# Retention keys by token: a DMA transpose of SBUF in place of TensorE transposes

## What was changed

Each head's whole `krT` (128 features x 1536 tokens, bf16) is turned into `kzf` (128 tokens x 12 chunks x 128 features) by one transposing DMA on the sync queue. It waits for the three key blocks and for the last `umm` planned so far, the last reader of `kzf`. ScalarE scales `kzf` into `kzb` in one instruction, and after it VectorE scales `kzf` in place. Both are planned behind the second gate block. `umm` waits for two new counters. The plan's items of `kz` and their banks are gone.

```diff
@@ rproj_gen: the plan
-        def kz(c6):
-            u = P.pool(RB, 1, 1)
-            P.kz[h, c6] = u
-            P.add("kz", h, c6, u)
-
-        kz(0)
-        yield 0.4
+        P.add("kz_trans", h, P.umm_last[0])
         ld = g_load[h]
         for i in range(6):
...
-            if i == 0:
-                kz(1)
-                yield 0.4
+            if i == 1:
+                P.add("kz_scale", h)
@@ TensorE
-    def kz(h, c6, u):
-        bank_free(u)
-        for c in range(6):
-            cc = 6 * c6 + c
-            ku = P.kr[h, cc // 4]
-            pe.wait_ge(S.adone[ku.b], ku.adone)
-            ins = tr(tp(u)[:, c * 128:(c + 1) * 128], T.krT[h % 2][:, cc * 128:(cc + 1) * 128], identb[:])
-        ins.then_inc(S.full[u.b], 1)
...
-            zu = P.kz[h, cc // 6]
-            if j == 0:
-                pe.wait_ge(S.vdone[zu.b], zu.vdone)
-            else:
-                pe.wait_ge(S.adone[zu.b], zu.adone)
+            pe.wait_ge((S.kzf, S.kzb)[j], h + 1)
@@ ScalarE
-    def kz(h, c6, u):
-        act.wait_ge(S.vdone[u.b], u.vdone)
-        A(T.kzb[:, 6 * c6:6 * c6 + 6, :], tp(u)[:, 0:768].rearrange("p (c d) -> p c d", c=6), AF.Identity,
-          scale=T.zt[:, 8 + h:9 + h]).then_inc(S.adone[u.b], 1)
+    def kz_scale(h):
+        act.wait_ge(S.k_tok, 16 * (h + 1))
+        A(T.kzb[:], T.kzf[:], AF.Identity, scale=T.zt[:, 8 + h:9 + h]).then_inc(S.kzb, 1)
@@ VectorE
-    def kz(h, c6, u):
-        bank_full(u)
-        TS(T.kzf[:, 6 * c6:6 * c6 + 6, :], tp(u)[:, 0:768].rearrange("p (c d) -> p c d", c=6), T.zt[:, h:h + 1], None, ALU.mult).then_inc(S.vdone[u.b], 1)
+    def kz_scale(h):
+        dve.wait_ge(S.kzb, h + 1)
+        TS(T.kzf[:], T.kzf[:], T.zt[:, h:h + 1], None, ALU.mult).then_inc(S.kzf, 1)
@@ the sync queue
+    def kz_trans(h, before):
+        sp.wait_ge(S.full[before.b], before.full)
+        for nb in range(3):
+            ku = P.kr[h, nb]
+            sp.wait_ge(S.adone[ku.b], ku.adone)
+        nc.sync.dma_start_transpose(out=T.kzf[:], in_=T.krT[h % 2][:]).then_inc(S.k_tok, 16)
```

More of the change, by code:

```diff
@@ L540, in make_plan @@
     nbo = [0]
-    P.kr, P.qr, P.kz, P.sg = {}, {}, {}, {}
+    P.kr, P.qr, P.sg = {}, {}, {}
+    P.umm_last = [P.ounit[P.nunits - 1][1]]
     P.ns = [0]
@@ L612, in rproj_time @@
     def rproj_time(h):
-        return 12 * 3.46 + 0.8 + (20.9 if h >= 2 else 0.0) + 0.9 * len(mod_after.get(h, ()))
+        return 12 * 3.46 + (20.9 if h >= 2 else 0.0) + 0.9 * len(mod_after.get(h, ()))
     held_last = []
@@ L621, in umm @@
             P.add("umm", h, c, c2, u)
+            P.umm_last[0] = u
             return u
@@ L1326, in pe_program @@
     does = dict(xtrans=xtrans, mod=mod, pmm=pmm, ztrans=ztrans, vpart=vpart, vtile=vtile, cktrans=cktrans, score=score, pv=pv, oout=oout,
-                rvmm=rvmm, rk=rk, rq=rq, rg=rg, kz=kz, umm=umm, rscore=rscore, head=head, rout=rout, mod_rows_out=mod_rows_out,
+                rvmm=rvmm, rk=rk, rq=rq, rg=rg, umm=umm, rscore=rscore, head=head, rout=rout, mod_rows_out=mod_rows_out,
                 gate=gate, ba=ba, br=br, oproj=oproj, h2trans=h2trans, ffg=ffg, ffu=ffu, down=down, dlast=dlast)
@@ L1588, in act_program @@
     does = dict(setup=setup, xnorm=xnorm, xtrans=xtrans, modulate=modulate, modulate_p=modulate_p, zfront=zfront, zrstd=zrstd,
-                vpart=vpart, vtile=vtile, exp=exp, decay=decay, rvout=rvout, ret0=ret0, rk=rk, rq=rq, kz=kz, rg=rg, state0=state0, lstep=lstep,
+                vpart=vpart, vtile=vtile, exp=exp, decay=decay, rvout=rvout, ret0=ret0, rk=rk, rq=rq, kz_scale=kz_scale, rg=rg, state0=state0, lstep=lstep,
                 pstep0=pstep0, gate=gate, oproj=oproj, h2trans=h2trans, h2mod=h2mod, ffg=ffg, devict=devict, dpart=dpart, ylast=ylast)
@@ L2035, in dve_program @@
                 zscale=zscale, ztrans=ztrans, vtile=vtile, cktrans=cktrans, nrm=nrm, oout=oout, rvout=rvout, rq=rq, build_dc=build_dc,
-                kz=kz, lstep=lstep, pstep0=pstep0, pstep1=pstep1, rscore=rscore, stats=stats, apply=apply, rout=rout,
+                kz_scale=kz_scale, lstep=lstep, pstep0=pstep0, pstep1=pstep1, rscore=rscore, stats=stats, apply=apply, rout=rout,
                 mod_rows=mod_rows, mod_rows_out=mod_rows_out, ba=ba, br=br, oproj=oproj, rstd2=rstd2, h2front=h2front,
@@ L2262, in end @@
             sp.wait_ge(S.yl_out[s], 32)
-    does = dict(setup=setup, xload=xload, tabs=tabs, zscale=zscale, vtile=vtile, rtab=rtab, oout=oout, ret0=ret0, states_out=states_out,
+    does = dict(setup=setup, xload=xload, tabs=tabs, zscale=zscale, vtile=vtile, rtab=rtab, oout=oout, ret0=ret0, kz_trans=kz_trans, states_out=states_out,
                 or_out=or_out, mod_rows_out=mod_rows_out, load_oa0=load_oa0, load_rest=load_rest, load_last=load_last, mT_out=mT_out,
@@ L2459, in build @@
         S.x1_in, S.x1_out, S.xnn, S.h2_act, S.h2_dve = sems("x1_in", 4), sems("x1_out", 4), sem("h2_normed"), sem("h2_act"), sem("h2_dve")
+        S.k_tok, S.kzf, S.kzb = sem("keys_by_token"), sem("key_scaled_fwd"), sem("key_scaled_bwd")
         S.yv, S.yv_act, S.fn, S.y_out, S.yl_out = sem("y_made"), sem("y_made_act"), sem("fn_mul"), sems("y_out", 4), sems("yl_out", 4)
```

## The computation

```python
def retention_dir(q, k, v, log_g, s0):
    # q, k (b,h,L,128), v (b,h,L,256); chunks of 128 tokens
    ...
    zeta = jnp.exp((RET_CHUNK - 1 - idx)[None, :] * log_g[:, None])        # (h,B)
    u = jnp.einsum('bhcjd,bhcje->cbhde', kc * zeta[None, :, None, :, None], vc)
    g_chunk = jnp.exp(RET_CHUNK * log_g)[None, :, None, None]

    def step(s, u_c):
        return g_chunk * s + u_c, s

    s_fin, s_prev = lax.scan(step, s0, u)
    ...
```

## Baseline

| what | before |
|---|---|
| time, median of 3 runs | 3494.64 us (3492.63 to 3640.57) |
| the profiled execution's own time | 3485.57 us |
| its span, slowest core | 3484.2 us |
| TensorE matmul busy | 3324.3 us (95%) |
| VectorE busy | 1071.8 us (31%) |
| ScalarE busy | 736.7 us (21%) |
| the retention heads | about 665 to 1300 us of the span |

### One profiled run, no edit

How to read it: one execution, slowest core, us unless ns; L and a number is a source line. 1 busy time by engine, 2 the same in 40 slices (tenths; PEclk the granted TensorE clock), 3 DMA queues, 4 the chain that set the end, 5 groups by cost and what they waited for, 6 DMA issues and landing times.

```text
span 3484.2 us, 52084 instructions; the slowest of 8 cores (3470.4 to 3484.2 us)
## 1 busy us (share of the span) xinstructions
PE 3324.3 (95%) x19749; PEld 1712.8 (49%) x19749; DVE 1071.8 (31%) x2662; ACT 736.7 (21%) x1590; POOL 183.1 (5%) x346
## 2 busy tenths in 40 slices
PE   1799999989999999999999999999999999999998
PEld 1345566646666644444444444444444444444444
DVE  1276553345555662111111462110121001300103
ACT  3245666522222220000000231100000000000002
POOL 0000000000000000000000000000000000000000
PEclk9899999999999999999999999999999999999999
DMA  9933211157777368422225949998899988999985
GB/s 205 185 71 66 42 41 44 32 99 143 142 136 143 80 134 199 79 58 61 58 58 112 260 154 189 189 169 152 151 188 194 171 155 154 162 218 172 170 145 133
DMA packets 86802, 462.89 MB, mean 133 GB/s; under 512 B 11232, under 2 KB 28576, under 8 KB 35232
## 3 DMA queue, kind: packets, MB, share of 16 engines
q0 software_dynamic: 51168, 348.15, 57.9%
q1 hardware_dynamic: 35392, 111.43, 9.2%
HBM read 759.66 MB, written 48.01 MB: 232 GB/s over the span
## 4 chain that ended last, share of the span: by engine, by line
PE 86%; DMA 7%; DVE 3%; issue 2%; ACT 1%; DVEq 0%; SPq 0%; ACTq 0%; POOLq 0%
PE pbk L1290 25%; PE pbk L1150 16%; PE pbk L1312 12%; PE pbk L1244 9%; PE pbk L1051 6%; PE pbk L1142 5%; PE pbk L1269 4%; PE pbk L1125 3%; DMA sb_xsl<-x 2%; PE pbk L1099 2%; DMA sb_wsl<-w_mod 2%; DMA sb_wsl<-w_g 1%; PE pbk L1042 1%; DMA sb_wsl<-w_out 1%; PE pbk L1322 1%
## 5 line engine op out<-in xcount | busy, mean ns | idle before, releaser
L1290 PE MATMUL pbk<-sb_hT,sb_wsl 128*128 128x512 bf16 x4224 | 912.8, 379 | 2.0 <-DMA sb_wsl<-w_g 1.9
L1150 PE MATMUL pbk<-sb_hT,sb_wsl 128*128 128x512 bf16 x3072 | 687.8, 381 | 4.5 <-ACT sb_kzb L1339 4.5
L1290 PEld LDWEIGHTS pbk<-sb_hT,sb_wsl 128*128 128x128 bf16 x4224 | 413.1, 98 | 500.4 <-issue 2.9
L1150 PEld LDWEIGHTS pbk<-sb_hT,sb_wsl 128*128 128x128 bf16 x3072 | 299.5, 98 | 351.9 <-issue 12.0
L1312 PE MATMUL pbk<-sb_wsl,sb_hid 128*128 128x512 bf16 x1936 | 418.3, 379 | 0.0
L1607 DVE TENSOR_TENSOR sb_hid<-pbk,sb_su 128x512 bf16<-128x512 f32 x132 | 91.1, 692 | 775.7 <-PE pbk L1290 775.7
L1312 PEld LDWEIGHTS pbk<-sb_wsl,sb_hid 128*128 128x128 bf16 x1936 | 189.4, 98 | 228.4
L1051 PE MATMUL pbk<-sb_wsl,sb_hT 128*128 128x512 bf16 x1024 | 257.1, 390 | 5.5 <-ACT sb_hT L1339 2.5
L1339 ACT ACTIVATE sb_pT<-pbk 128x512 bf16<-128x512 f32 x416 | 228.8, 598 | 103.6 <-PE pbk L1099 87.6
L1339 ACT ACTIVATE sb_su<-pbk 128x512 bf16<-128x512 f32 x132 | 78.8, 597 | 787.0 <-PE pbk L1290 787.0
L1607 DVE TENSOR_TENSOR sb_tB<-pbk,sb_bcg 128x512 f32<-128x512 f32 (+1 forms) x97 | 66.1, 682 | 430.7 <-PE pbk L1312 362.2
(11 more groups left out here) (167 smaller groups left out, 2411.4 us busy)
## 6 DMA issues: line engine op xcount, KB each, us to landing
sb_wsl<-w_g POOLq DMA_DIRECT2D x66, 1024.0 KB, 21.9
sb_wsl<-w_u POOLq DMA_DIRECT2D x66, 1024.0 KB, 21.3
sb_wsl<-w_d POOLq DMA_DIRECT2D x60, 1024.0 KB, 8.9
sb_wsl<-w_in POOLq DMA_DIRECT2D x57, 1024.0 KB, 14.9
sb_wsl<-w_mod POOLq DMA_DIRECT2D x48, 1024.0 KB, 10.6
sb_x<-x SPq DMA_DIRECT2D x12, 1024.0 KB, 7.9
x1s<-sb_x SPq DMA_DIRECT2D x12, 1024.0 KB, 4.4
sb_x<-x1s SPq DMA_DIRECT2D x12, 1024.0 KB, 37.3
```

The costliest lines, as they stand in the source:

```text
L1150: ins = mm(pbk[u.b][:], lhsT=wv(ld, 16, 256)[:, k, c0:c0 + 128], rhs=hT[:, k, b * 512:(b + 1) * 512], start=k == 0, stop=k == 15)
L1290: ins = mm(pbk[u.b][:], lhsT=wv(ld, 16, 256)[:, k, e * 128:(e + 1) * 128], rhs=hT[:, k, b * 512:(b + 1) * 512], start=k == 0, stop=k == 15)
```

## Expected

TensorE was taken to bound the retention heads, where the change acts. Of 18.5 us at most removed, 16.5 us were counted and nothing added: 3494.6 - 16.5 = 3478 us, range 3466 to 3510 us.

## On the chip

Change in run time: +0.85%.

The kernel became slower: the ratio of the time after to the time before is 1.0085, with a 95% interval of 1.0065 to 1.0105. The prediction was 3478 us, faster by 0.5%. The medians of ten runs each (3670.9 us after, 3590.81 us before) contain runs in which one half of the chip was held at a lower clock; without those the times are 3511.5 to 3534.5 us after and 3492.5 to 3494.6 us in the four fastest of before, and the ratio rests on such runs alone. The profiled execution of after took 3520.91 us.

What follows compares the result with a forecast made beforehand.

Steps and rivals of the forecast that it cites:

- What the change removes: On TensorE in the retention heads: sixteen transpose batches and waits behind scalings go, 18.5 us at most, 16.5 us counted.
- ScalarE and VectorE: no load added: On ScalarE two scalings of 0.90 us become one of about 1.8 us; VectorE's part grows no more than that.
- The time at hand for the transfer: In each head, from the state stores' issue to the scaling behind the second gate projection: some 26 us.
- The step that failed: On the sync queue: a plain 256 KB store lands after 5.5 us; a transpose several times slower still fits.
- The way to the other side: Transpose takes 50+ us, ScalarE stops emptying banks, TensorE stands 10-15 us in eight heads: about 3585 us; over 2% slower: 0.11.

## Review

### Why the prediction was wrong

The main cause of the loss: a transposing DMA that is in flight together with weight loads can slow itself and them. By itself it landed in 3.8 us; beside loads it took up to 33.7 us on the slowest core, and in three of the eight heads there the 1 MB `w_mod` tile asked for 0.5 to 1.9 us after it took 27 to 33 us where the median is 10. That tile has a single slot and is needed about 12 us after it is asked for, so TensorE stood for the difference: 65.9 us in five waits on the slowest core, against 5.2 to 8.1 us on any core before. With the transposes held apart in time from the weight loads, and nothing else altered, the loss was gone: the ratio to before was 0.9932 (0.9882 to 0.9982), where the change as made has 1.0085 (1.0065 to 1.0105). Three of the four executions of before behind that 0.9932 had two cores at a lower granted clock; against the fourth, 3487.7 us at an equal clock, the kernel with the two held apart, 3479.7 to 3481.4 us, has 0.998.

- **What the change removes: right, a little too small.** The transposes on TensorE and its waits behind their scalings were put at 18.5 us at most, of which 16.5 us were counted, as some waiting should come back. With the transfer left out after the first head, all else as in the change, the slowest core of the profiled execution went from 3484.2 to 3465.4 us, by 18.8 us, and the medians of the two halves of the chip by 21 us. So hardly any of the waiting came back.
- **ScalarE and VectorE: no load added, right.** On ScalarE one scaling of 1.57 us took the place of two of 0.90 us, estimated at 1.8 us. VectorE's single scaling took 0.61 us where it had two of 0.61 us a head, and it waited 4.0 us in all for ScalarE's on the slowest core.
- **The time at hand for the transfer: right, but the transfer did not always keep to it.** The time was put at some 26 us with a start behind the state stores, and the transposes did start there. Three on the slowest core took 27.2 to 33.7 us; that ScalarE still waited for none of them was luck, as TensorE's own standstill had pushed the scaling back. Nor did it wait in the first head, where a few microseconds were thought possible.
- **The step that failed: that a transpose several times slower than a plain transfer would still fit, and so cost nothing.** The sum asked only whether the keys arrive in time. It had no term for what the transfer does to the others on the same 16 engines, though these were busy at a share of 0.74 in the heads, and a `w_mod` tile had about 2 us to spare (10.3 us to landing, needed after about 12). A plain copy of the same 384 KB at the same place did no harm: in whole rows and in pieces of 256 bytes, in as many packets as the transpose has, the waits for `w_mod` stayed at 6 to 14 us. The bytes, the size and the number of packets were harmless, and the transposing transfer was not.
- **The way to the other side: wrong path.** The prediction's way to a slower kernel had ScalarE sitting in front of a transfer of 50 us or more and TensorE out of banks, for 3585 us. TensorE stood for weights, ScalarE never waited for the keys, and the time was lost in some heads and not in others.

The sum closes on the slowest core, number 6. Without the later transposes, in another execution, the same core has 3453.0 us; its `w_mod` waits are then 5.8 us, and 65.9 us with them, so 60.1 us more; together that is 3513.1 us, and 3519.9 us were measured. The last 6.8 us are mostly TensorE's clock. These are windows of that core around one such wait (columns: window, PE, PEld, DVE, ACT, POOL, clock, DMA share, GB/s):

```profile
1000.00:1016.00 16.00, 0.43 (x4) 0.14 (x2) 2.09 (x8) 0.00 (x0) 0.00 (x0) 0.62 0.97 72
1016.00:1023.00 7.00, 6.46 (x66) 5.13 (x68) 3.21 (x16) 0.37 (x1) 1.05 (x2) 0.66 0.55 96
1023.00:1040.00 17.00, 16.92 (x118) 8.72 (x118) 10.11 (x43) 3.85 (x5) 0.53 (x1) 1.00 0.85 148
```

The granted clock falls while TensorE stands and is back only behind the first work: 0.66 on average over 7 us, which is part 2.4 and part 1.2 GHz. There 32 matmuls of 256 columns took 5.31 us, against 3.66 us at the full clock. Behind the other two long waits of this core, 22.4 and 20.8 us, the same group took 6.18 and 5.91 us: 6.4 us more than at the full clock in the three places.

The records of single packets show more of how the transpose and the loads stop each other. Where the core stood for 16 us, 15 of the transpose's packets began between 991.43 and 992.26 us and all of them ended at 999.9 us, and two weight packets of 8 KB beside them took 8.1 and 7.7 us. Half of the 1536 packets of 256 bytes of that transpose took 18 ns or less, as in the plain copy in pieces. Over all heads 609 of the 12288 such packets on this core took more than 0.5 us, and make 725 of their 996 us; in the plain copy the longest took 69 ns. This looks as if the engines of one transpose wait for the one that still has another queue's packet in hand; no run isolates that, so the cause inside the engines stays open. Nor was it tried which hold matters more, that of the transpose until the loads have landed or that of the next load until the transpose has.

### What to carry to other kernels

Before work moves from a compute engine to a DMA, ask which transfers will be in flight beside it and which of them has the least to spare, and not only whether the new transfer lands in time. Time a transposing DMA beside the real traffic, and look at its worst case: 3.8 us by itself became 27 to 34 us in three heads of the slowest core, with the load beside it as late. If it is worth having, place it in a gap between loads and hold the next load until it has landed; that turned a loss of 0.85% into a gain of 0.2% at an equal clock (0.7% by the ratio with its interval), where the kernel without the transfers gains 0.6 to 0.7%.

### What was not expected of the hardware

- The slowdown is mutual. A 1 MB load that takes 10 us took 27.1 us beside a transpose that took 27.2 us, and in 18 of 40 slices of the 28 us the 16 engines moved 10 to 41 GB/s together, while nearly the same packets in plain mode moved at 213 GB/s. A plain copy beside loads was late as well, up to 20.1 us against 2.6 to 2.8 us by itself, but the loads beside it were not. By the median of each core the transposes (10.1 to 14.8 us) were hardly later than the plain pieces (9.6 to 12.1 us): the loss lies in the worst few.
- The issue of the transpose kept the sync queue for 1.55 us in the first head and for up to 17.9 us in a later one on the slowest core. The plain copy in pieces also kept it, for up to 14.1 us. In the kernel with the transposes no transfer of this queue ended a wait of TensorE, ScalarE or VectorE in these heads, so this cost nothing.
- Kept apart from the weight loads, a transpose still took 3.7 to 6.2 us. The longest of core 0, 5.8 us, had a pause of over 2 us, in which 20 of its packets stayed in progress until 973.8 us. Next to it the view of that stretch (969 to 975 us) has a single packet of another kind, an instruction fetch, which took 0.9 us of the pause:

```profile
GB/s 0 0 0 0 0 0 0 0 0 0 5 123 200 207 195 116 17 0 0 0 109 0 0 0 0 0 3 9 9 10 9 12 259 287 292 294 283 284 11 0
DMA packets 1569, 0.41 MB, mean 68 GB/s; under 512 B 1568, under 2 KB 1568, under 8 KB 1568
...
q8 instruction: 1, 0.02, 1.0%
```
